# Attention heads taken in pairs, and the first block's input projections by seven half-size products a chunk

## What was changed

- Projections: eight of the nine chunks of the first layer (all but the first) and five of the second layer's (numbers 2, 4, 6, 7, 8 in the order of the stream) are computed by `pe_seven`: four row blocks by 128 columns of weights against 256 tokens, seven times. In the token-major ones each of the seven is split into two products of 128 tokens by 128 columns. The seven results lie in one set of four banks for every chunk; GpSimd forms the weight sums, ScalarE copies the first product, VectorE adds the results into P, in its program order: those of chunks 1 and 2 ahead of the GELU, of 3 behind its squares, of 4 behind the gated norm, of 5 to 7 between the norms of q and k, of 8 behind the last norm and ahead of the lambda steps that release the attention.
- The neighbourhood attention takes two heads a unit: two 64-row score products, maxima and reciprocals of both at once. The differential attention keeps one head a unit but in the order head 0, head 1 for one query tile.
- Values of both attentions are formed for a pair of heads, each head's 64 columns of V against its own weights into its own half of the output partitions.

```diff
+IN1_SEVEN = ((1, 2, 3, 4, 5, 6, 7, 8), (2, 4, 6, 7, 8))
-        WT = area(19456, 1024, z2=2, k=4)
+        WT = [area(at, 1024, z2=2, k=4) for at in (19456, 26560)]
...
         def pe_in1(pe, li):
...
+                if c in IN1_SEVEN[li]:
+                    j = in1_item(li, c)
+                    second.pe_seven(pe, n, INB_CHUNKS * li + j, INB_ITEMS * li + j, h, second.in1_sums,
+                                    ready=second.seven_ready(pe, 2 * li, INB_SUMS * li) if j == 0 else None,
+                                    base=r0 + 2 * c, w_sums=second.in1_w_sums[j % 2], token_major=IN1_ORDER[c] in TOKEN_MAJOR)
+                else:
...
+        def pool_in1(pool, li):
+
+            second.seven_views()
+            pool.wait_ge(S["n_normed"], KT * (2 * li + 1))
+            for j, c in enumerate(IN1_SEVEN[li]):
+                before = in1_chunk(li, IN1_SEVEN[li][j - 2]) if j >= 2 else sched[f"1in{li}"][0] - 1
+                second.pool_seven(pool, in1_chunk(li, c), before=before, w_sums=second.in1_w_sums[j % 2])
...
         def pe_attention(pe, li, units, u0):
...
+                width = 32 if kind == "diff" else 64
+                for c in range(2):
+                    p = (heads[0] % 2) * 64 + c * width
                     ins = pe.matmul(bank(2 * (u % 2) + c)[:, 0:TOK - st * SEQ], queries[p:p + width], keys[p:p + width],
                                     start=True, stop=True)
...
                 for k in range(nk):
                     kt = 2 * st + k
-                    ins = pe.matmul(bank(6)[:, 0:128],
-                                    P[:, vs + kt // 2, (kt % 2) * 256 + (hd // 2) * 128:(kt % 2) * 256 + (hd // 2) * 128 + 128],
-                                    WT[:, u % 2, k, :], start=k == 0, stop=k == nk - 1)
+                    for j in range(2):
+                        v0 = (kt % 2) * 256 + (heads[-1] // 2) * 128 + 64 * j
+                        ins = pe.matmul(bank(6)[64 * j:64 * j + 64, 0:128], P[:, vs + kt // 2, v0:v0 + 64],
+                                        WT[g % 2][:, j, k, :], start=k == 0, stop=k == nk - 1)
...
         def dve_attention(dve, li, units, u0):
...
+                scores = bank(b, 2).rearrange("p (c k) -> p c k", c=2)[:, :, 0:n]
                 if kind == "na" and st == 0:
-                    part = bank(b)[:, 0:SEQ]
-                    dve.tensor_tensor(part, part, NAB[:, hd, qt, :], ALU.add)
+                    part = scores[:, :, 0:SEQ]
+                    dve.tensor_tensor(part, part, NAB[:, heads[0]:heads[0] + 2, qt, :], ALU.add)
                     dve.drain()
...
         def units_of(li):
             out = []
             for st in range(2 if li < DEPTH - 1 else 1):
-                out += [(kind, st, hd, qt) for kind in ("diff", "na") for hd in range(4) for qt in range(2)]
+                for half in range(2):
+                    for qt in range(2):
+                        out += [("diff", st, (2 * half + j,), qt) for j in range(2)]
+                out += [("na", st, (2 * half, 2 * half + 1), qt) for half in range(2) for qt in range(2)]
...
         def act_mixers1(act, li):
...
+                if c in IN1_SEVEN[li]:
+                    second.act_seven(act, INB_ITEMS * li + in1_item(li, c))
...
         def dve_mixers1(dve, li):
...
+            def seven(c):
...
+                second.dve_seven(dve, in1_chunk(li, c), INB_ITEMS * li + in1_item(li, c), out, one_set=True, token_major=token_major)
...
+            dve.wait_ge(S["h_ready"], KT * (2 * li + 1))
+            second.dve_sums(dve, h, second.in1_sums)
...
     def pe_seven(...):
         b["arrived"](pe, n)
...
         for pair, names in enumerate(((1, 2), (7, 6), (4, 5), (3,))):
+            if base is not None and pair in (0, 2):
+                pe.wait_ge(b["S"]["bank_free"], base - 1 + pair // 2)
             if pair == 1:
                 pe.wait_ge(T["w_sums"], chunk + 1)
             for j, i in enumerate(names):
                 dst = self.seven_bank(item, pair)[:, width * j:width * (j + 1)]
...
+                if token_major:
+                    for tt in range(2):
+                        for k in range(nk):
+                            if ready is not None and tt == 0:
+                                ready(i, k)
+                            ins = pe.matmul(dst[:, 128 * tt:128 * (tt + 1)],
+                                            self.seven_moving(x, sums, i, k, nk)[:, 128 * tt:128 * (tt + 1)],
+                                            self.seven_weights(n, i, k, nk, w_sums), start=k == 0, stop=k == nk - 1)
+                    continue
```

More of the change, by code:

```diff
@@ L165, in build_program @@
         DATA1 = CONST1 + C1["end"]
-        assert DATA1 + D1["end"] <= 28672
+        assert DATA1 + D1["end"] <= 26560
         def c1(name, n=128):
@@ L345, in pe_in1 @@
                 n = in1_chunk(li, c)
[L346 to L364, removed]
+                if c in IN1_SEVEN[li]:
[4 more added lines that the diff above has]
+                else:
+                    arrived(pe, n)
+                    for half in range(2):
+                        if c > 0:
+                            pe.wait_ge(S["bank_free"], r0 + 2 * c - 1 + half)
+                        slot, dst = n % RING, bank(2 * half)
+                        if IN1_ORDER[c] in TOKEN_MAJOR:
+                            for tt in range(2):
+                                tok = half * SEQ + tt * 128
+                                for k in range(KT):
+                                    if c == 0 and half == 0 and tt == 0:
+                                        pe.wait_ge(S["h_ready"], KT * 2 * li + k + 1)
+                                    ins = pe.matmul(dst[:, tt * 256:(tt + 1) * 256], h[:, k, tok:tok + 128],
+                                                    w[:, slot, k, :], start=k == 0, stop=k == KT - 1)
+                            ins.then_inc(S["products"], 1)
+                        else:
+                            tok = in1_tokens(li, c)
+                            k_products(pe, dst[:, 0:tok], lambda k: w[:, slot, k, half * 128:(half + 1) * 128],
+                                       lambda k: h[:, k, 0:tok])
@@ L482, in pe_attention @@
         def pe_attention(pe, li, units, u0):
+            t0 = 2 * G0[li]
             def scores(u):
-                kind, st, hd, qt = units[u]
-                g = u0 + u
+                kind, st, heads, qt = units[u]
                 if u >= 2:
[L487 to L492, removed]
+                    pe.wait_ge(S["exp_done"], u0 + u - 1)
+                keys = P[:, (4 if kind == "diff" else 10) + heads[0] // 2, st * SEQ:TOK]
+                queries = P[:, (2 if kind == "diff" else 8) + heads[0] // 2, st * SEQ + qt * 128:st * SEQ + qt * 128 + 128]
+                width = 32 if kind == "diff" else 64
+                for c in range(2):
+                    p = (heads[0] % 2) * 64 + c * width
                     ins = pe.matmul(bank(2 * (u % 2) + c)[:, 0:TOK - st * SEQ], queries[p:p + width], keys[p:p + width],
@@ L509, in values @@
-            def values(u):
[L510 to L514, removed]
+                kind, st, heads, qt = units[u]
+                nk = 4 - 2 * st
+                for c, hd in enumerate(heads):
+                    t = head_of(units, u) + c
+                    pe.wait_ge(S["weights_ready"], t0 + t + 1)
+                    if t >= 2:
+                        pe.wait_ge(S["wt_ready"], t0 + t - 1)
+                    for k in range(nk):
+                        ins = pe.transpose(bank(4 + hd % 2)[:, k * 128:(k + 1) * 128],
+                                           EXPO[:, u % 2, c, k * 128:(k + 1) * 128], ident[:, :])
+                    ins.then_inc(S["wt_psum"], 1)
@@ L539, in pe_attention, with head_of @@
                     pe_ada(pe, ada, i)
+        def head_of(units, u):
+            return sum(len(units[i][2]) for i in range(u))
         def next_ada_at(li, u, units):
@@ L546, in act_attention @@
         def act_attention(act, li, units, u0):
+            t0 = 2 * G0[li]
             def exponentials(u):
-                kind, st, hd, qt = units[u]
-                g = u0 + u
-                act.wait_ge(S["max_ready"], g + 1)
+                kind, st, heads, qt = units[u]
+                act.wait_ge(S["max_ready"], u0 + u + 1)
                 if u >= 2:
-                    act.wait_ge(S["wt_psum"], g - 1)
+                    act.wait_ge(S["wt_psum"], t0 + head_of(units, u - 1))
                 n = TOK - st * SEQ
-                count = 2 if kind == "diff" else 1
-                for c in range(count):
+                for c in range(2):
                     ins = act.activation(EXPO[:, u % 2, c, 0:n], bank(2 * (u % 2) + c)[:, 0:n], ACT.Exp,
@@ L561, in copy_wt @@
             def copy_wt(u):
[L562 to L566, removed]
-                nk = 4 - 2 * st
-                act.copy(WT[:, u % 2, 0:nk, :], bank(4 + u % 2)[:, 0:nk * 128].rearrange("p (k q) -> p k q", k=nk))\
```

(99 more changed lines are left out.)

84 lines of the change are left out of this document (50 added, 34 removed).

## What the kernel has to compute

```python
# widths: D_MODEL 1024, GROUP_W 256, 4 heads of 64 in each attention, IN_W = 9 * 256 = 2304
p, pc = h @ w_in[li], hc @ w_in[li]                 # latent and context stream, 256 tokens each

def diff_core(q, k, v, lam):                        # q, k: 4 heads x 2 halves of 32
    s = einsum('bhcqd,bhckd->bhcqk', q, k) * (DIFF_QK ** -0.5)
    a = softmax(s, axis=-1)
    return einsum('bhqk,bhkd->bhqd', a[:, :, 0] - lam * a[:, :, 1], v)

# neighbourhood attention, latent queries: biased and masked local scores (256 keys)
# beside the scores of the 256 context keys, one softmax over both, 4 heads of 64
s = concatenate([q @ k_local * scale + bias, q @ k_context * scale], axis=-1)
o = softmax(s) @ concatenate([v_local, v_context])
# context queries: the same heads over the context keys alone (layer 0 only)

y = concatenate([fourier_mix(...), diff_attention(...), na_attention(...), chunk_gmlp(...)])
x = x + m_lat[2] * (y @ w_out[li])
```

## The kernel as it stood

| | |
|---|---|
| median of 3 executions | 2966.58 us (2956.06 to 2972.48) |
| the profiled execution | 2964.01 us, span of the profile 2962.2 us |
| mean granted TensorE clock | 0.979 of full speed |
| TensorE busy (PE) | 2822.7 us, 95% of the span |
| TensorE weight loads (PEld) | 2232.1 us, 75% |
| VectorE (DVE) | 1575.8 us, 53% |
| ScalarE (ACT) | 675.4 us, 23% |
| GpSimd (POOL) | 926.6 us, 31% |
| read from HBM | 344.62 MB, 120 GB/s over the span |
| chain that ended last, by engine | PE 81%, DVE 9%, ACT 4%, the rest 6% |

### Its profile

One profiled execution on the slowest core, in us unless ns is written; L12 is line 12 of the kernel. 1 busy time (PEld: TensorE's weight loads), 2 busy tenths in 40 slices (PEclk: granted clock), 3 DMA queues, 4 the chain that ended last, 5 costly groups with the idle time before them and its releaser, 6 DMA issues.

```text
span 2962.2 us, 41023 instructions
## 1 busy us (share of the span) xinstructions
PE 2822.7 (95%) x16033; PEld 2232.1 (75%) x16033; DVE 1575.8 (53%) x2664; ACT 675.4 (23%) x1386; POOL 926.6 (31%) x705
## 2 busy tenths in 40 slices
PE   7999999999899999999978889999999999999999
PEld 3566488888666799744448889788688886698899
DVE  2237378773235588555567775684545122224772
ACT  1124121110123221133235555320100002321000
POOL 1000045554200166300134442553455440020565
PEclk8999999999999999999999999999999999999999
DMA  7447222222415544534432231312122223111443
GB/s 292 170 170 259 111 73 92 92 86 100 156 71 211 188 157 170 207 141 164 124 97 76 73 87 40 118 72 86 71 90 95 86 86 130 60 44 44 152 163 127
DMA packets 108360, 357.82 MB, mean 121 GB/s; under 512 B 41200, under 2 KB 60400, under 8 KB 69136
## 3 DMA queue, kind: packets, MB, share of 16 engines
q1 hardware_dynamic: 86432, 334.65, 32.1%
q10 hardware_dynamic: 20160, 15.40, 1.6%
q0 software_dynamic: 1584, 5.21, 0.6%
HBM read 344.62 MB, written 10.62 MB: 120 GB/s over the span
## 4 chain that ended last, share of the span: by engine, by line
PE 81%; DVE 9%; ACT 4%; DVEq 2%; issue 2%; DMA 2%; POOLq 0%; POOL 0%; ACTq 0%; SPq 0%
PE psum L2955 38%; PE psum L233 16%; PE psum L358 4%; PE psum L267 3%; PE psum L663 3%; PE psum L2506 2%; PE psum L493 1%; ACT h_sb L1116 1%; PE psum L520 1%; DMA ring<-in_stream 1%; PE psum L1640 1%; PE psum L1622 1%; PE psum L2607 1%; PE psum L505 1%; DVE arena L1063 1%
## 5 line engine op out<-in xcount | busy, mean ns | idle before, releaser
L2955 PE MATMUL psum<-arena,ring 128*128 128x256 f32 (+1 forms) x3128 | 559.1, 331 | 0.9 <-DVE arena L3033 0.9
L2955 PEld LDWEIGHTS psum<-arena,ring 128*128 128x128 f32 x3128 | 488.8, 191 | 45.0 <-DVE arena L3033 1.5
L233 PE MATMUL psum<-h_sb,ring 128*128 128x512 f32 (+1 forms) x1248 | 480.3, 543 | 20.7 <-ACT h_sb L1116 18.0
L233 PEld LDWEIGHTS psum<-h_sb,ring 128*128 128x128 f32 x1248 | 238.9, 194 | 250.6 <-issue 228.1
L2955 PE MATMUL psum<-arena,c 128*128 128x256 f32 (+1 forms) x1952 | 359.2, 333 | 1.7 <-DVE c L2974 1.7
L2955 PEld LDWEIGHTS psum<-arena,c 128*128 128x128 f32 x1952 | 308.8, 191 | 31.6 <-issue 1.9
L2983 POOL TENSOR_TENSOR rows<-ring 128x512 f32<-128x512 f32 (+1 forms) x70 | 89.8, 1283 | 621.6 <-DVE arena L3013 333.5
L2983 POOL TENSOR_TENSOR c<-ring 128x512 f32<-128x512 f32 (+1 forms) x73 | 95.1, 1303 | 597.6 <-PE psum L2955 283.9
L2955 PE MATMUL psum<-h_sb,ring 128*128 128x256 f32 (+1 forms) x1264 | 227.5, 334 | 1.0 <-DVE arena L1063 0.8
L2985 POOL TENSOR_TENSOR ring<-ring 128x512 f32<-128x512 f32 x143 | 216.1, 1511 | 23.4 <-issue 3.5
L2999 ACT COPY kst<-psum 128x256 f32<-128x256 f32 (+1 forms) x99 | 31.7, 320 | 837.1 <-PE psum L2955 812.2
(11 more groups left out here) (362 smaller groups left out, 4418.1 us busy)
## 6 DMA issues: line engine op xcount, KB each, us to landing
ring<-in_stream SPq DMA_DIRECT2D x302, 1024.0 KB, 4.8
arena<-decays SPq DMA_DIRECT2D x24, 256.0 KB, 4.9
ring<-gsums SPq DMA_DIRECT2D x20, 256.0 KB, 4.2
keys_d<-kst ACTq DMA_DIRECT2D x16, 256.0 KB, 3.9
arena<-gsums SPq DMA_DIRECT2D x12, 256.0 KB, 4.3
x_sb<-in_x ACTq DMA_DIRECT2D x1, 2048.0 KB, 19.2
arena<-in_rpb POOLq DMA_DIRECT2D x32, 64.0 KB, 8.4
keys_d<-c ACTq DMA_DIRECT2D x8, 256.0 KB, 5.0
```

The lines of the kernel that those rows point to most:

```text
L233: ins = pe.matmul(out_ap, lhs(k), rhs(k), start=first and k == 0, stop=last and k == nk - 1)
L2955: ins = pe.matmul(dst, self.seven_weights(n, i, k, nk), self.seven_moving(x, sums, i, k, nk, width), start=first and j == 0 and k == 0, st ...
```

## Expected

TensorE was taken to bound both places. Projections save 12 + 3 = 15 us, less 2 for the handover and 4 for stalls, net 9; attentions keep 20 of 23. Sum -29 us, so 2938 us; range 2922 to 2956 us.

## Timing with the edit

Faster: a run takes 1.6% less time than it did.

| | |
|---|---|
| changed kernel, median of 4 executions | 2918.31 us (2915.71 to 2921.46) |
| kernel before, beside it | 2965.83 us (2956.06 to 2972.48) |
| difference of the medians | 47.5 us shorter |
| ratio | 0.9839, 95% interval 0.9813 to 0.9866 |
| span of the profile | 2917.5 us, before 2962.2 us |

A forecast was written before the change was run, and what follows sets the result against it.

The forecast's parts named there:

- The bound: First layer's projections and both attentions: TensorE bounds them, the projections from end to end, the attentions nearly so.
- Feature-major chunks: Projections: a chunk falls from 13.73 to about 12.0 us, saving 1.7; seven of them give 12 us.
- Token-major chunks: Projections: 112 instructions with 128 moving columns take 12.9 us at best against 13.81; 0.5 us saved each, 3 us for six.
- Stalls: Projections: one set of four banks, with VectorE's additions queued behind GELU and norms, costs 4 us of stalls.
- The handover: Last projection chunk of each layer: a VectorE addition and the lambda steps precede the attention, costing 2 us in all.
- Side-by-side scores: Second attention: pairing heads' score products on different rows saves 1.05 us a latent pair, 8 us, and some 2 in context pairs.
- Values: Attentions: value products split over columns fall from 1.78 to about 1.1 us a pair; 11 us latent, 2 us context.
- VectorE's limit: Attentions: VectorE comes close to being the limit, so only 20 of the 23 us saved are kept.
- The case given for slower: 13 chunks each wait about 3 us, 39 us; attentions gain only 15; ends near 2978 us; chance of slower 0.04.

## Afterwards

### Why the time fell by more than was forecast

**The main cause.** TensorE bounds both places, and the change took TensorE time off the path in four ways, nearly all of which came through:

- Seven products instead of eight: the projections became 18.4 us shorter.
- Score products of two heads side by side on different rows of the array: 10.8 us by the chain of waits. With both put on the same rows the attentions took 9.2 us longer.
- Value products of two heads side by side on different columns: 14.6 us by the chain of waits. With both put on the same columns the attentions took 17.9 us longer.
- The transposes of two heads in one run: 1.9 us, by the chain of waits alone; no run put them apart again.

The last three make 27.3 us; less 1.2 us by which TensorE idled more there, that is the 26.5 us of the attentions to within half a us. With the projections' 18.4 us the stages gave 44.9 us, against 44.7 us between the spans of the two profiles. The medians differ by 47.5 us, and code that is the same in all kernels moves by up to 6.5 us between runs, so the last 3 us are not assigned to any step. The forecast was 29 us: it priced the token-major chunks 5 us too dear, and took off 4 us for stalls and 3 us for VectorE that did not come.

**The bound.** That TensorE sets the end in both places was right. With the attentions alone changed their stages fell by 26.3 us, and with the projections alone theirs fell by 18.4: in their stages the parts add up.

**Feature-major chunks.** The forecast was 1.7 us a chunk from the pace of the feed-forward stage, 12 us for seven chunks. They went from 13.73 to 12.09 us, or from 13.93 to 12.28 where products of another form stand ahead, 11.5 us in all: right.

**Token-major chunks: the step that was mis-sized.** The forecast took 871 instructions in 100 us from a stage with 128 moving columns, that is 115 ns an instruction, called the resulting 12.9 us a best case and counted 0.5 us a chunk, 3 us in all. But TensorE was busy for only 97.60 us of that stretch, all of it with such products: 97.60 / 871 = 112 ns, which gives 12.55 us for a chunk. The idle 2.4 us had been counted into the price. The chunk takes 112 instructions at 112 ns, 12.50 us, and six of them gave 1.31 us each, 7.9 us. With these chunks put back to whole products the projections took 6.9 us longer, the rest being the shorter handover.

**Stalls: a step that failed.** The forecast took off 4 us for waits on one set of four banks and on VectorE's queue. There were none: from chunk 1 on, TensorE's only wait in the projections, in either layer, is this one (the waits of TensorE in the changed kernel: engine line, waited for, us in total, times, longest us), the handover to the attention:

```profile
PE psum L513 <- DVEq L895: 1.2, 1, 1.2
```

The trace of the kernel before already had what was needed to see it: in the first layer each chunk is followed by 1.86 us of conditioning products and up to 5 us of mixer products that need none of these banks, and in the second the plain chunks and mixer products stand between. The closest call was chunk 3, whose additions VectorE makes only behind the GELU. Its timeline in the changed kernel (start us, us; the squares and sums of the gated norm behind the GELU, then the addition of chunk 3 that frees the first half of the banks, and its last one), with chunk 4 in the chain of waits behind it:

```profile
106.10 2.14 DVE L833 TENSOR_TENSOR arena<-arena 128x1024 f32<-128x1024 f32 x1
108.31 1.22 DVE L835 TENSOR_REDUCE small<-arena 128x16 f32<-128x1024 f32 x1
...
110.26 0.42 DVE L3134 TENSOR_TENSOR kst<-kst,psum 128x256 f32<-128x256 f32 x1
...
111.76 0.41 DVE L3145 TENSOR_TENSOR arena<-kst,psum 128x256 f32<-128x256 f32 x1
```

```profile
112.01 12.09 PE psum L3038 x56
```

The first half of the banks is free at 110.7 us, 1.3 us ahead of chunk 4 at 112.0, with mixer products of TensorE in between. Over 1.3 us more of VectorE work at that point should have made TensorE wait; no run tried it.

**The handover.** The forecast took 2 us for the additions and lambda steps at the end of both layers. By the chunks (11.5 + 7.9 us) and the stages (18.4 us) it cost 1.0 us.

**Scores, values and transposes.** The chain of waits of the kernel before has, for one head with context queries, scores, transposes and values (start us, us):

```profile
277.01 0.63 PE psum L493 x2
...
278.64 0.37 PE psum L505 x2
279.01 0.45 PE psum L520 x4
```

Side-by-side scores were forecast at 10 us. Two heads went from 2.10 to 1.06 us for latent and from 1.26 to 0.63 us for context queries, 8 x 1.04 + 4 x 0.63 = 10.8 us; put back on the same rows they cost 9.2 us, as two of them in a row take 1.91 us and not 2.10. Values were forecast at 1.78 to about 1.1 us a latent pair and 2 us for context pairs, 13 us; they went to 1.02 and from 0.90 to 0.59 us, 16 x 0.76 + 8 x 0.31 = 14.6 us. The transposes of two heads of the neighbourhood attention in one run take 1.02 us where two runs took 1.18, and 0.59 where two took 0.74 for context queries, 8 x 0.16 + 4 x 0.15 = 1.9 us that the forecast did not have. Products on different halves of the array took 1.06 us where the same half took 1.91 (rows), and 1.02 where the same half took 1.89 (columns). This agrees with the Trainium skill, TensorE: Matmul & The Clock Gate, Part 3, which says that products in different row strips or different column strips run concurrently.

**VectorE's limit: another term that was not there.** The forecast kept 20 of 23 us because VectorE would come near to being the limit. In the changed attentions it is busy 58.2 of 79.2 and 36.2 of 50.4 us, less than before (66.7 and 41.0), since maxima and reciprocals of two heads share an instruction and one copy takes both heads' outputs. Behind the start of each stage TensorE waited for VectorE as little as before: 0.5 us a layer for a copy of an output, and 1.7 us behind the stage. What grew is the wait for the first exponentials, which need the first maxima: from 1.9 to 2.8 us in the first layer and from 0.4 to 1.2 in the second. The forecast's 3 us were not lost in the units themselves.

**The case given for slower.** It had each of the 13 chunks wait about 3 us for GpSimd's weight sums or VectorE's additions. With 2.8 us more GpSimd work for each chunk the projections stayed at 135.15 and 116.24 us: the sums are ready 8 us before they are used in chunk 2, and 4 us at the tightest chunk, the first.

Together: 5 us of token-major chunks, 4 of stalls, 1 of handover and 6.5 in the attentions (3 of them the term for VectorE) were taken off or left out too cautiously, and 0.5 us of feature-major chunks counted too much: 16 us in all, which separates the 29 us of the forecast from the 44.9 us of the stages. The median ended 3.7 us below the range.

### What to carry to other kernels

Where the engine that bounds a stage loses instructions, take the full saving first, and charge a wait only after placing it: when does the producer finish, and when does the bounding engine come to it, with all the unrelated work in between. A price per instruction is read from the chain of waits over one homogeneous piece, or from a window divided by its busy time, not by its length. Two products that each use half of the array's rows or columns should be issued next to each other and on different halves: in float32 that took 1.06 us for both scores where the same half took 1.91.

### What the runs showed of the hardware that was not expected

- A smaller stationary side is hardly cheaper by itself: with 128 moving columns, an instruction with 64 stationary columns took 109 ns when its neighbour used the same columns (eight more of them took 0.87 us), one with 128 stationary columns 111 ns, though the weight load itself shrank from 192 to 137 ns. The gain of the new form (1.02 us for 16) is overlap.
- Small products have a cost that comes once a run of them. With 64 stationary columns 16 took 1.89 us and eight 1.02, so about 0.15 us does not grow with their number; four transposes took 0.59 us and eight 1.02, again some 0.15 us beyond 0.108 each. That is what a pair's transposes in one run save. What makes up the 0.15 us was not looked into.
- GpSimd and VectorE slow each other where both read two operands from SBUF. Timelines of the changed kernel, first GpSimd, then VectorE, at the same time; then a VectorE product of 1024 elements when GpSimd is idle:

```profile
104.02 3.14 POOL L3068 TENSOR_TENSOR ring<-ring 128x512 f32<-128x512 f32 x1
```

```profile
102.82 3.20 DVE L829 TENSOR_TENSOR arena<-arena 128x2048 f32<-128x2048 f32 x1
```

```profile
130.02 1.22 DVE L862 TENSOR_TENSOR arena<-arena 128x1024 f32<-128x1024 f32 x1
```

  GpSimd's sum took 3.14 us instead of 1.27, and VectorE's product of 2048 elements 3.20 instead of 2.29 (L821 shortly before); that of 1024 elements took 2.14 us beside GpSimd and 1.22 alone. The Trainium skill, SBUF — State Buffer, "SBUF: two separate sides", calls the port pair that the two share an exclusive lock, which a VectorE instruction with two SBUF inputs takes too, with the one that comes second blocked for the whole instruction of the first; these rows agree: VectorE's product ends at 106.02 and GpSimd's sum, begun at 104.02, at 107.16, which is 1.14 us later and about its 1.27 us alone; VectorE's next one, begun at 106.10, ends at 108.24, 1.08 us behind that and about its 1.22 us alone. It cost nothing here, as neither engine bounds the stage.
- The granted clock behind one and the same gap differs from run to run: TensorE idled 1.16 us ahead of the second layer's attention both times, and products behind it ran at a granted clock of 1.00 (2.4 GHz) in the changed kernel and at 0.50 (1.2 GHz) in the run with the projections alone, where this stage took 2.7 us more than in the kernel before. What tips it was not found.
- The second layer's attention now runs with the DMA engines busy for 0.96 of the time, at 375 GB/s (before 0.84, 308 GB/s), fetching conditioning weights. TensorE did not wait for them yet; a still shorter attention is likely to meet that limit next, which was not tried.
